# Second phase of a diffusion trunk step: projection blocks, row-sum steps and the prompts' residual placed anew

**Profiler page.** The page is one execution under the profiler, slowest core; times in us unless marked ns, Lnnn a source line. Parts: engine busy times, 40 slices in busy tenths (PEclk is TensorE's granted clock), DMA queues, the critical chain, the costliest instruction groups (busy, mean ns, idle before and its releaser), DMA issues.

```text
span 709.0 us, 9760 instructions; the slowest of 8 cores (699.5 to 709.0 us)
## 1 busy us (share of the span) xinstructions
PE 601.1 (85%) x2748; PEld 237.4 (33%) x2748; DVE 388.4 (55%) x471; ACT 368.4 (52%) x585; POOL 285.0 (40%) x243
## 2 busy tenths in 40 slices
PE   2898858999979989978988677989889797989674
PEld 0134324445425445433332222333233232323221
DVE  1005264163365355156576566777777777887614
ACT  3104654575475475434655254576665757576422
POOL 4000252513544633463467981535344433525210
PEclk9997988979999999989999898999999999999868
DMA  8999730030130110007942331010110202020212
GB/s 227 322 273 308 232 111 31 1 120 1 16 119 2 16 60 2 0 1 126 261 109 70 120 118 60 26 64 31 63 58 31 89 31 89 31 90 18 86 47 119
DMA packets 19907, 63.37 MB, mean 89 GB/s; under 512 B 4496, under 2 KB 5520, under 8 KB 17808
## 3 DMA queue, kind: packets, MB, share of 16 engines
q1 hardware_dynamic: 14832, 56.32, 23.0%
q0 software_dynamic: 5024, 6.42, 6.2%
HBM read 58.29 MB, written 10.88 MB: 98 GB/s over the span
## 4 chain that ended last, share of the span: by engine, by line
PE 63%; ACT 10%; DMA 9%; POOL 6%; issue 6%; DVE 3%; SPq 1%; POOLq 0%; ACTq 0%; DVEq 0%
PE p_O L619 10%; PE p_M L671 9%; PE p_A L594 8%; PE p_A L397 8%; PE p_A L598 6%; PE p_O L397 4%; DMA s_aout<-w_ada 3%; DMA s_g_v_bc<-g_v 3%; PE p_A L406 3%; PE p_M L643 3%; ACT s_PT L839 2%; DMA s_xin<-xs 2%; ACT s_xn L711 2%; PE p_O L406 2%; POOL s_yres L1302 2%
## 5 line engine op out<-in xcount | busy, mean ns | idle before, releaser
L839 ACT ACTIVATE s_PT<-p_A 128x1024 bf16<-128x1024 f32 x160 | 162.4, 1023 | 111.2 <-PE p_A L598 107.9
L1112 DVE TENSOR_TENSOR s_accD<-s_accD,s_PT 128x1024 f32<-128x1024 f32 x104 | 172.0, 1654 | 37.6 <-ACT s_PT L839 34.6
L1278 POOL TENSOR_TENSOR s_accP<-s_accP,s_PT 128x1024 f32<-128x1024 f32 x40 | 101.7, 2542 | 86.9 <-ACT s_PT L839 86.0
L619 PE MATMUL p_O<-s_PT,s_ckv_tok 128*128 128x512 bf16 x320 | 98.5, 390 | 39.7 <-ACT s_PT L839 25.1
L594 PE MATMUL p_A<-s_QpT,s_ckvT 128*128 128x512 bf16 x320 | 98.0, 389 | 0.1
L1196 POOL TENSOR_TENSOR s_sga<-s_vt 128x512 f32<-128x512 f32 x20 | 20.8, 1039 | 96.1 <-ACT s_vt L747 96.1
L619 PEld LDWEIGHTS p_O<-s_PT,s_ckv_tok 128*128 128x128 bf16 x320 | 25.2, 98 | 82.6 <-issue 66.6
L598 PE MATMUL p_A<-s_QrR,s_KrT 64*128 64x512 bf16 x256 | 51.0, 395 | 0.0
L594 PEld LDWEIGHTS p_A<-s_QpT,s_ckvT 128*128 128x128 bf16 x320 | 31.6, 100 | 40.5 <-issue 5.2
L1156 DVE TENSOR_TENSOR s_yres<-p_M,s_xres 128x512 f32<-128x512 f32 x32 | 22.0, 691 | 40.7 <-PE p_M L671 34.6
L891 DVE TENSOR_SCALAR s_xn<-s_xin,s_rst 128x1024 bf16<-128x1024 f32 x20 | 14.7, 778 | 53.1 <-ACT s_rst L690 53.1
(11 more groups left out here) (235 smaller groups left out, 954.8 us busy)
## 6 DMA issues: line engine op xcount, KB each, us to landing
s_xin<-xs SPq DMA_DIRECT2D x16, 512.0 KB, 4.4
s_xres<-xs SPq DMA_DIRECT2D x16, 512.0 KB, 3.4
ys<-s_yres SPq DMA_DIRECT2D x16, 512.0 KB, 2.7
s_wo_st<-w_o SPq DMA_DIRECT2D x8, 512.0 KB, 3.4
s_xin<-xp SPq DMA_DIRECT2D x4, 512.0 KB, 9.2
s_QpT<-w_ada SPq DMA_DIRECT2D x2, 1024.0 KB, 13.2
s_aout<-w_ada SPq DMA_DIRECT2D x2, 1024.0 KB, 21.4
s_sgb<-w_ada SPq DMA_DIRECT2D x2, 1024.0 KB, 27.2
```

The costliest lines, as they stand in the source:

```text
L619: ins = pe.matmul(psO[:, hh * 512:(hh + 1) * 512], lhsT=ckv_tok[:, c * 128:(c + 1) * 128], rhs=PT[U % 4][:, hh * 512:(hh + 1) * 512], star ...
L839: act.activation(out=PT[U % 4][:, :], in_=psA[U % 2][:, :], func=AF.Exp).then_inc(a_exp, 1)
L1112: dve.tensor_tensor(out=ad[:, :], in0=ad[:, :], in1=PT[U % 4][:, :], op=ALU.add).then_inc(v_acc, 1)
L1278: pool.tensor_tensor(out=accP[:, :], in0=accP[:, :], in1=PT[U % 4][:, :], op=ALU.add).then_inc(p_acc, 1)
```

**Starting point.**

| what | value |
|---|---|
| time, median of 3 runs | 712.03 us (709.03 to 714.91) |
| profiled execution | 710.56 us, span of its slowest core 709.0 us |
| spans of the cores | 699.5 to 709.0 us |
| PE busy | 601.1 us (85%) |
| VectorE (DVE) busy | 388.4 us (55%) |
| ScalarE (ACT) busy | 368.4 us (52%) |
| GpSimd (POOL) busy | 285.0 us (40%) |
| granted TensorE clock, mean of slowest core | 0.934 |
| first and last exponential of the units | start at 329.0 and 664.5 us |

**Task.**

```python
def _block_attention(q_nope, q_ropes, key_sets):
    ...
        s = jnp.concatenate(logits, axis=-1).astype(jnp.float32) * ATTN_SCALE
        p = jax.nn.softmax(s, axis=-1).astype(v_all.dtype)
        return jnp.einsum('bhqk,bkhv->bqhv', p, v_all)
...
def _back(x, gate, a_out, attn, g_b, w_o):
    y = jnp.concatenate([a_out, attn * jax.nn.silu(g_b)], axis=-1) @ w_o
    return x + gate * y
...
    y_prompt = _rmsnorm(xp, final_g)
    y_sample = _rmsnorm(xs, final_g)
```

**Change tried.**

`POOL_CHUNKS` becomes 0, 3, 6, 9, 12, 15. The two running sums are joined two units ahead of the pass's end, before VectorE adds the last two units. `rln` is split into `rln` (logarithm, unit +4) and `rex` (exponential and GpSimd's product, unit +6), `vup` moves from unit +7 to +10. The projection blocks get single places: whole at borders of passes, in halves at units +5 to +8 of a pass, and elsewhere. In `ob` 3 the last four blocks come at units 151 to 158. `ysq` is split so that the small logarithm and exponential (`yrs`) come a unit later. The prompts' residual goes from GpSimd to VectorE, without the buffers `tmpy`.

```diff
@@ -24,7 +24,7 @@
 NCH = NKEY // 128
 W_COLS = {"ck": (1536, 448), "v": (512, 512), "u": (0, 512), "ga": (1024, 512), "gb": (1984, 512)}
 W_ORDER = ("v", "u", "ck", "ga", "gb")
-POOL_CHUNKS = (2, 5, 8, 11, 14, 17)
+POOL_CHUNKS = (0, 3, 6, 9, 12, 15)
@@ -68,24 +68,32 @@
     for pb in range(8):
         u = 20 * (pb + 1)
-        put(u, ("comb", pb))
+        put(u - 2, ("comb", pb))
         put(u + 2, ("rsum", pb))
-        put(u + 5, ("rln", pb))
-        put(u + 7, ("vup", pb))
+        put(u + 4, ("rln", pb))
+        put(u + 6, ("rex", pb))
+        put(u + 10, ("vup", pb))
     for k in range(8):
         put(10 + k, ("gate", k))
         put(20 + 2 * k, ("wog", k))
+
     for ob in range(NB):
+        b0 = 40 * ob
+        at = [(b0 + 12, b0 + 13), (b0 + 20, b0 + 20), (b0 + 25, b0 + 26), (b0 + 27, b0 + 28), (b0 + 34, b0 + 35),
+              (b0 + 40, b0 + 40), (b0 + 45, b0 + 46), (b0 + 47, b0 + 48)]
+        sq = [b0 + 27, b0 + 34, b0 + 47, b0 + 53]
+        if ob == 0:
+            at[0] = (20, 20)
+        if ob == NB - 1:
+            at[4:] = [(b0 + 31, b0 + 32), (b0 + 33, b0 + 34), (b0 + 35, b0 + 36), (b0 + 37, b0 + 38)]
+            sq = [b0 + 27, b0 + 32, b0 + 36, b0 + 43]
+        for i in range(8):
+            for k in range(2):
+                put(at[i][k], ("op", ob, i // 2, i % 2, k))
         for j in range(4):
-            for n in range(2):
-                for k in range(2):
-                    if ob == 0:
-                        u = 28 + 3 * j + n
-                    else:
-                        u = 40 * ob + (9 if j < 2 else 21) + 4 * j + 2 * n + k
-                    put(u, ("op", ob, j, n, k))
-            put(u + (5 if ob else 2), ("ysq", ob, j))
-            put(u + (7 if ob else 3), ("yfin", ob, j))
+            put(sq[j], ("ysq", ob, j))
+            put(sq[j] + 1, ("yrs", ob, j))
+            put(sq[j] + 2, ("yfin", ob, j))
     return side
@@ -106,8 +114,8 @@
     for j in range(4):
         plan += [("op", 4, j, n, k) for n in range(2) for k in range(2)]
         if j > 0:
-            plan += [("ysq", 4, j - 1), ("yfin", 4, j - 1)]
-    plan += [("ysq", 4, 3), ("yfin", 4, 3)]
+            plan += [("ysq", 4, j - 1), ("yrs", 4, j - 1), ("yfin", 4, j - 1)]
+    plan += [("ysq", 4, 3), ("yrs", 4, 3), ("yfin", 4, 3)]
     return plan
...
@@ -637,7 +646,7 @@
                         ins.then_inc(M_full, 1)
                 elif kind == "rsum":
                     pb = step[1]
-                    pe.wait_ge(v_comb, pb + 1)
+                    pe.wait_ge(v_acc, (pb + 1) * (20 - len(POOL_CHUNKS)))
                     for hh in range(2):
                         bank = open_m(("rsum", pb, hh))
                         pe.matmul(bank, lhsT=ones_f[:, :], rhs=accD[pb % 2][:, hh * 512:(hh + 1) * 512], start=True,
@@ -849,17 +858,23 @@
                     if pb > 0:
                         act.wait_ge(M_done, mdone(("vup", pb - 1, 1)))
                     act.activation(out=rinv[:, :], in_=psM[:, :], func=AF.Ln).then_inc(M_done, 2)
+                elif kind == "rex":
+                    pb = step[1]
                     act.wait_ge(M_done, mdone(("rsum", pb, 1)))
                     act.activation(out=rinv[:, :], in_=rinv[:, :], func=AF.Exp, scale=-1.0).then_inc(a_rinv, 1)
                 elif kind == "ysq":
                     _, ob, j = step
                     r = 4 * ob + j
                     if ob == 0:
-                        act.wait_ge(p_y, 2 * r + 2)
+                        act.wait_ge(v_py, 2 * r + 2)
                     else:
                         act.wait_ge(M_done, mdone(("op", ob, j, 1)))
-                    chained(act.activation(out=sqj[:, :], in_=yres[r % 2][:, :], func=AF.Square, scale=1.0 / 32.0,
-                                           accum_out=ss[:, 140 + r:141 + r]))
+                    act.activation(out=sqj[:, :], in_=yres[r % 2][:, :], func=AF.Square, scale=1.0 / 32.0,
+                                   accum_out=ss[:, 140 + r:141 + r]).then_inc(a_ysq, 1)
+                elif kind == "yrs":
+                    _, ob, j = step
+                    r = 4 * ob + j
+                    act.wait_ge(a_ysq, r + 1)
                     rstd(140 + r, 1, a_ry)
@@ -1102,19 +1117,21 @@
                     if c not in POOL_CHUNKS:
                         dve.wait_ge(a_exp, U + 1)
                         ad = accD[pb % 2]
-                        if c == 0:
+                        if c == 1:
                             if pb >= 2:
                                 dve.wait_ge(M_full, mfull(("rsum", pb - 2, 1)))
                             dve.tensor_copy(out=ad[:, :], in_=PT[U % 4][:, :]).then_inc(v_acc, 1)
                         else:
                             s, v = acc_done(U)
                             dve.wait_ge(v_acc, v - 1)
+                            if c == 18:
+                                dve.wait_ge(v_comb, pb + 1)
                             dve.tensor_tensor(out=ad[:, :], in0=ad[:, :], in1=PT[U % 4][:, :],
                                               op=ALU.add).then_inc(v_acc, 1)
                 elif kind == "comb":
                     pb = step[1]
                     dve.wait_ge(p_acc, (pb + 1) * len(POOL_CHUNKS))
-                    dve.wait_ge(v_acc, (pb + 1) * (20 - len(POOL_CHUNKS)))
+                    dve.wait_ge(v_acc, (pb + 1) * (20 - len(POOL_CHUNKS)) - 2)
                     ad = accD[pb % 2]
                     dve.tensor_tensor(out=ad[:, :], in0=ad[:, :], in1=accP[:, :], op=ALU.add).then_inc(v_comb, 1)
                 elif kind == "ocv":
@@ -1139,22 +1156,23 @@
                                       op=ALU.add).then_inc(M_done, 2)
                 elif kind == "op" and step[4] == 1:
                     _, ob, j, n, _ = step
-                    i = 2 * (4 * ob + j) + n
                     dve.wait_ge(M_full, mfull(step[:4]))
-                    if 2 <= i < 8:
-                        dve.wait_ge(p_y, i - 1)
-                    if i == 0:
-                        dve.wait_ge(M_done, mdone(("gate", 1, 1)))
+                    r = 4 * ob + j
+                    if n == 0:
+                        dve.wait_ge(d_xr[r % 3], 16 * (r // 3 + 1))
+                        if r >= 2:
+                            dve.wait_ge(d_y[r % 2], 16 * (r // 2))
+                        else:
+                            dve.wait_ge(M_done, mdone(("gate", 1, 1)))
+                    y, x = yres[r % 2][:, n * 512:(n + 1) * 512], xres[r % 3][:, n * 512:(n + 1) * 512]
                     if ob == 0:
-                        dve.tensor_tensor(out=tmpy[n][:, :], in0=mbank[TB.M[step[:4]] % 2],
+                        dve.tensor_tensor(out=y, in0=mbank[TB.M[step[:4]] % 2],
                                           in1=gate_bc[1][:, n * 512:(n + 1) * 512], op=ALU.mult).then_inc(M_done, 1)
+                        dve.wait_ge(M_done, mdone(step[:4]))
+                        dve.tensor_tensor(out=y, in0=y, in1=x, op=ALU.add).then_inc(v_py, 1)
                     else:
-                        r = 4 * ob + j
-                        if n == 0:
-                            dve.wait_ge(d_xr[r % 3], 16 * (r // 3 + 1))
-                            dve.wait_ge(d_y[r % 2], 16 * (r // 2))
-                        dve.tensor_tensor(out=yres[r % 2][:, n * 512:(n + 1) * 512], in0=mbank[TB.M[step[:4]] % 2],
-                                          in1=xres[r % 3][:, n * 512:(n + 1) * 512], op=ALU.add).then_inc(M_done, 1)
+                        dve.tensor_tensor(out=y, in0=mbank[TB.M[step[:4]] % 2], in1=x,
+                                          op=ALU.add).then_inc(M_done, 1)
                 elif kind == "yfin":
                     _, ob, j = step
                     r = 4 * ob + j
@@ -1277,7 +1295,7 @@
                             pool.wait_ge(p_acc, v - 1)
                             pool.tensor_tensor(out=accP[:, :], in0=accP[:, :], in1=PT[U % 4][:, :],
                                                op=ALU.add).then_inc(p_acc, 1)
-                elif kind == "rln":
+                elif kind == "rex":
                     pb = step[1]
                     pool.wait_ge(a_rinv, pb + 1)
                     o = (pb // 2) * 2048 + (pb % 2) * 1024
@@ -1289,18 +1307,6 @@
                     pool.wait_ge(M_done, mdone(("gate", 1, 1)))
                     pool.tensor_tensor(out=w_og[:, k * D:(k + 1) * D], in0=wo_st[k % 2][:, :], in1=gate_bc[0][:, :],
                                        op=ALU.mult).then_inc(p_wog, 1)
-                elif kind == "op" and step[4] == 1 and step[1] == 0:
-                    _, ob, j, n, _ = step
-                    r = 4 * ob + j
-                    pool.wait_ge(M_done, mdone(step[:4]))
-                    if n == 0:
-                        pool.wait_ge(d_xr[r % 3], 16 * (r // 3 + 1))
-                        if r >= 2:
-                            pool.wait_ge(d_y[r % 2], 16 * (r // 2))
-                        else:
```

(12 more changed lines are left out.)

**After the run.** Change in run time: -0.93%.

The changed kernel takes 704.68 us (median of 12 runs; the kernel before 711.03 us, also 12): ratio 0.9907, 95% interval 0.9886 to 0.9927. It is faster by 0.9%, less than a third of the forecast 23 us. The profiled execution took 702.42 us, the slowest core's span is 700.7 us, the spans are 689.6 to 700.7 us.

The account below looks back on a forecast made before the run. TensorE was taken to set the pace only in steady state, with two waits per pass and VectorE and GpSimd close behind; 10 + 11 + 2 + 1.2 - 1.5, about 23 us, 712 to 689 us, range 679 to 701.

Parts of the forecast that it names:

- Five steady passes: Attention passes of 20 units: projection matmuls and split ScalarE steps fill TensorE's two waits, about 2 us per pass, 10 us.
- VectorE and GpSimd take turns on operands in SBUF: Attention passes: a 1.22 us VectorE add takes 3.17 us beside GpSimd, so about 2 us per pass return, not 3.4.
- Second pass: Second attention pass, 65.5 us: moving 9 us of residuals off GpSimd to VectorE gives 54 us, 11 less.
- First pass and its border: Border of the first attention pass: claimed to give 2 us.
- Last pass: Last pass: three more projection blocks, about 5 us of TensorE, mostly fill waits; 1.5 us lost.
- Join taken from ahead of the tail: Ahead of the tail: moving the join of the running sums away gives 1.2 us.
- The strongest way to the other side: Borders: VectorE late on projection banks, TensorE's clock falls to 0.85, 3 us more in seven passes, 722 us; slower 0.04.

**Why the prediction was wrong.**

The forecast was 689 us, range 679 to 701; 704.68 us was measured. It had the direction and the place where most is gained, and missed the size. The main cause of the small outcome: the change puts the join of the running sums ahead of VectorE's copy out of the product accumulator, which the next pass's products wait for. The projection block at the border should have filled TensorE's wait; the copy now ends later by almost the same time. With nothing changed but the join put back behind the copy, the kernel takes 696.11 instead of 704.68 us, and a steady pass 37.0 instead of 38.6 us. These 8.6 us are a little over half of the 15.7 us between forecast and measurement; most of the rest is in the first and the last pass, below.

Step by step, with the differences of the stretches between row sums as means over the cores (a pass is 20 units; a block is eight projection matmuls, 1.74 us of TensorE):

- **Five steady passes, forecast -10 us, measured -2.4 us.** This is the step that failed. The forecast took both waits of a pass (1.74 us at the border, 1.63 us behind logarithm and exponential) as time that more matmuls fill, 2.0 us of it in each pass, and put the move of the join into the sum only as a gain ahead of the tail; that the join now stands ahead of the copy which ends the first of these waits was in no term. The second wait did go (a new one of 0.87 us stands before a projection block in the middle of every second pass, for VectorE's product behind the value expansion, and one of 0.92 us, for an exponential, in the passes between). The first stayed at 1.14 to 1.47 us, since the copy (L1142 in the kernel after) starts 3.19 us behind the last products where it started 1.7 us behind them before. With the join behind the copy, these passes give 195.4 - 184.9 = 10.5 us, near the forecast's term; so what can be filled was judged rightly, and the join was overlooked. One more border costs: in pass 5 the wait is 2.39 us on every core, and the pass takes 40.0 us where it took 39.2. The early join and GpSimd's other units alone, put into the kernel before, with no projection block at the border, cost: 733.03 us, passes of 42.6 us instead of 39.1.
- **Why VectorE is late at the border at all.** The forecast named it: VectorE and GpSimd take turns on operands in SBUF. With GpSimd's sums cut to 64 of 1024 columns, so that most of each sum is left out, the changed kernel takes 673.11 us and a steady pass 35.6 us, 0.4 us above TensorE's 35.24 us busy; the cut also spares GpSimd's own time, but no wait in a steady pass of the changed kernel is put down to a GpSimd sum. Of VectorE's 104 adds, those with no GpSimd operation beside them take 1.23 us at most, before and after. Turns show in the timeline after: GpSimd's add starts at 517.88 us and takes its 2.13 us; VectorE's begins at 518.12 us, takes 2.96 us, and ends 1.07 us behind GpSimd's; a residual that reads one operand from PSUM takes 0.69 us while GpSimd is at work:

```profile
513.16 2.12 POOL L1296 TENSOR_TENSOR s_accP<-s_accP,s_PT 128x1024 f32<-128x1024 f32 x1
513.34 0.69 DVE L1174 TENSOR_TENSOR s_yres<-p_M,s_xres 128x512 f32<-128x512 f32 x1 [2.13 <-PE p_M L680]
...
517.88 2.13 POOL L1296 TENSOR_TENSOR s_accP<-s_accP,s_PT 128x1024 f32<-128x1024 f32 x1 [2.60 <-ACT s_PT L848]
518.12 2.96 DVE L1129 TENSOR_TENSOR s_accD<-s_accD,s_PT 128x1024 f32<-128x1024 f32 x1
```

  The Trainium skill, page "SBUF — State Buffer", section "SBUF: two separate sides", says that a VectorE operation with two SBUF inputs and a GpSimd operation that reads SBUF lock one pair of ports for the whole instruction, and the later one fully blocks. The trace agrees: 2.96 against 1.22 us for the same add.
- **Second pass, forecast -11 us, measured -12.8 us.** The residual off GpSimd is one part: with the residual back on GpSimd and all else as changed, it takes 57.2 us instead of 51.5. The other 7.0 us (64.2 to 57.2) come with four projection blocks that are now elsewhere, worth 4 x 1.74 = 7.0 us of TensorE; they are paid again, two in the pass before and two in the last. That the blocks are all of it was not tried by itself. By this count the pass's own gain is near 6 us, so the nearness of 11 and 12.8 is partly luck: the forecast laid the 11 us on the residual and took what the moved blocks cost elsewhere as 1.5 us. Its prices were off too: eight halves of 1.27 us are 10.2 us on GpSimd, not 9, and on VectorE the operation takes not 0.6 us but 2.05 us in the median, since it too has both operands in SBUF and takes turns.
- **First pass and its border, forecast -2 us, measured +2.6 us.** Two blocks, 3.5 us, now stand ahead of its row sums; by subtraction the stretch is 0.9 us shorter without them. The forecast had the gain of the border and left out that these blocks lengthen this stretch.
- **Last pass, forecast +1.5 us, measured +5.3 us.** The forecast let three more blocks disappear in waits. Cut at the row sums it holds two more than before, and they cost nearly their full 3.5 us. Another 1.9 us is a wait that the forecast had not seen: four output blocks in eight units come back to two output tiles before the store is done, VectorE stands 2.36 us in front of everything else in its queue, and the last row sums come late. With three output tiles the pass takes 42.1 us instead of 44.0, and the kernel 696.6 us; 3.5 us of that gain come from waits for stores in the final stretch, which the kernel before has as well.
- **Join taken from ahead of the tail, forecast -1.2 us: not seen against the kernel before.** The last row sums wait for VectorE's adds 6.95 us (5.00 us before). One operation less stood behind the last add, and VectorE came to that add later. With the join put back, the last pass and what is behind it take 1.0 us more, so the term may be there, but single cores differ by more than that.
- **The clock.** The strongest way to the other side was that VectorE falls behind at borders and the clock falls with it. In the changed kernel the waits stayed short in most passes and the granted clock of a steady pass at 1.00. With the early join alone the border waits were 3.21 to 3.44 us, the granted clock of these passes 0.93 to 0.95, and the kernel slower by 3%: that way is real, though the wait is for the copy and not, as the forecast had it, for the projection banks, and the clock stays above 0.85. The copy comes about as late in both kernels (3.4 and 3.2 us behind the products), so it seems to be the projection blocks at the borders that keep the changed kernel from it; that was not tried by itself.

The terms with their measured sizes: +0.5 (start) + 2.6 - 12.8 - 2.4 + 5.3 + 0.2 = -6.6 us.

**What to carry to other kernels.**

When filler is put into a wait, look at the queue of the engine that ends the wait: here VectorE's copy ends it, and a 1.23 us operation moved ahead of that copy undid most of a 1.74 us fill. Count side work by stretch before and after: what leaves the worst stretch has to be paid where it lands, at full price if TensorE is the limit there. And where blocks are drawn together, ask whether the output buffers come back in time, since an in-order queue turns one store's wait into a wait of all that stands behind it.

**What the runs showed of the hardware.**

The turn-taking of VectorE and GpSimd was worth more than any order of the work that was tried: with GpSimd's sums nearly gone, the same program is 31.6 us faster (704.68 to 673.11), though VectorE is busy only 30.68 of 38.10 us in a steady pass and GpSimd 15.93. Such busy times contain the time spent on the other's turn: the same add is 1.22 or 2.96 us busy.

And the clock can fall within a steady pass around a wait of a few microseconds. Behind the wait of 3.44 us a pair of product matmuls took 1.01 us, at the granted clock's lower level of 1.2 GHz, and 0.59 us, at 2.4 GHz, behind waits of 1.44 and 1.74 us. Behind the changed kernel's longer wait in pass 5, of 2.39 us, it was 1.01 us on the core shown here, and the granted clock from 578.8 to 583.0 us was 0.61:

```profile
575.99 1.04 POOL L1292 CAST s_accP<-s_PT 128x1024 f32<-128x1024 bf16 x1 [6.81 <-ACT s_PT L848]
576.31 1.79 DVE L1129 TENSOR_TENSOR s_accD<-s_accD,s_PT 128x1024 f32<-128x1024 f32 x1 [0.46 <-ACT s_PT L848]
578.03 0.68 DVE L1142 CAST s_o_sb<-p_O 128x512 bf16<-128x512 f32 x1
...
578.85 1.01 PE L628 MATMUL p_O<-s_PT,s_ckv_tok 128*128 128x512 bf16 x2 [2.39 <-DVE s_o_sb L1142]
```

The length of the wait doesn't decide it alone: the same 2.39 us stand on all eight cores. On four of them the granted clock of that pass was 0.96 and the pass took 40.7 to 40.9 us, on the other four it stayed at 1.00 and the pass took 39.3 us; the passes beside it took 38.1 us on all. What divides the cores isn't shown.

Why VectorE is later in that pass can be read above: GpSimd's copy starts first, and VectorE's add behind it takes 1.79 us. At the border one pass earlier VectorE's add starts first (537.61 us) and takes 1.23 us, and GpSimd's copy, which starts 0.03 us later, takes 2.09 us in place of 1.04. So with the order of the two starts the wait at the border went from 1.44 to 2.39 us. What shifts the start was not tried.
